# A router that works on raw rows: transposes moved between the mixer's last pieces, the token's norm applied in the logits

## The diff under test

The router now multiplies raw rows of x. `wr`, the router's weights, is multiplied once by the norm's gain and scale (`Af`); the shift's part, a sum over the shift times `wr`, is made once and added to the bias row. The token's factor `rstd` enters where the logits leave PSUM. TensorE transposes each quarter of x as soon as it is there: quarters 0 and 1 between the pieces `wo1`, `wo2` and `wo3`, quarters 2 and 3 after `wo3`; ScalarE (three quarters) and VectorE (the last) copy them out unscaled. The scaled rows `xn2` for the gather are made by ScalarE after the softmax's exponentials. The first round of the selection reads the probabilities from PSUM, and expert 0's ranks are used without the copy to `cur`.

```diff
@@ -126,7 +126,7 @@
 
 PIECES = ([f"ada{u}" for u in ADA_FIRST] + names("n1_", 4) + names("uf", 2) + names("dfta", 4) + names("dftb", 2)
           + with_ada(names("v", 4) + names("b", 4) + names("c", 4) + names("ga", 4) + names("gb", 4))
-          + names("wf", 4) + names("wc", 4) + names("wo", 4) + names("n2_", 4)
+          + names("wf", 4) + names("wc", 4) + ["wo0", "wo1", "n2_0", "wo2", "n2_1", "wo3", "n2_2", "n2_3"]
           + ["rt", "lg", "pt", "pm"]
           + names("n3_", 4) + names("qa", 2) + ["kc", "ks", "vs", "kw", "vw", "hp", "za0", "hk", "za1", "kcT", "vcn"]
           + names("qb", 2) + names("kb", 2) + names("vb", 2) + names("zb", 2)
@@ -394,10 +394,13 @@
         assert routing.at <= pm.at
         ysb = pm(T)
         prob = pm(TT * NE).rearrange("p (t e) -> p t e", t=TT)
+        wrb = pm(KT * NE).rearrange("p (k e) -> p k e", k=KT)
+        wrsum = pm(NE)
         pp = pm((NE + 1) * 4).rearrange("p (e t c) -> p e t c", e=NE + 1, t=TT)
         cur = pm(4)
         ahead_at = ARENA - KT * 32 - NE - 2 * SLOT
-        assert pm.at <= ahead_at
+        sqjunk = gaT[:, 4:8, :]
+        assert pm.at <= min(ahead_at, ga_at + 4 * T)
         e_ahead = [arena[:, ahead_at:ahead_at + SLOT], arena[:, ahead_at + SLOT:ahead_at + 2 * SLOT], x_moe]
 
 
@@ -535,7 +538,7 @@
         r_lg, r_exp, r_prob, r_sel = sem("r_lg"), sem("r_exp"), sem("r_prob"), sem("r_sel")
         e_rep, e_gath, e_xe, e_selTp, e_selT = (sem(n) for n in ("e_rep", "e_gath", "e_xe", "e_selTp", "e_selT"))
         e_sel, e_xg, e_xeTp = sem("e_sel"), sem("e_xg"), sem("e_xeTp")
-        x1_sq = sem("x1_sq")
+        x1_sq, wr_set, r_base = sem("x1_sq"), sem("wr_set"), sem("r_base")
         gate_y_set, x2_sq, xg_done, w_sq = sem("gate_y_set"), sem("x2_sq"), sem("xg_done"), sem("w_sq")
         x4_sq, xm_sq, n_hi, y_hi = sem("x4_sq"), sem("xm_sq"), sem("n_hi"), sem("y_hi")
         e_sil, e_gu, e_hTp, e_hT = (sem(n) for n in ("e_sil", "e_gu", "e_hTp", "e_hT"))
@@ -964,7 +967,7 @@
 
             pool.wait_ge(x1_sq, 4)
             root_of_quarters().then_inc(n_rstd, 1)
-            pool.wait_ge(n_xn, 2)
+            pool.wait_ge(n_rstd, 2)
             pool.wait_ge(mod_done, 4)
             for j in range(4):
                 rows_ = slice(32 * j, 32 * j + 32)
@@ -1140,26 +1143,33 @@
                 for h in range(4):
                     high.ahead(C1AT[f"{nm}{h}"])
 
-            act.wait_ge(n_rstd, 1)
-            act.wait_ge(n_xn, 1)
+            def turned_piece(h):
+                i = AT[f"n2_{h}"]
+                piece(act, i)
+                nc.scalar.copy(xTm[:, 2 * h:2 * h + 2, :], G(i).rearrange("p (k t) -> p k t", k=2)).then_inc(g_free[i % 4], 1)
+
             for h in range(4):
+                if h >= 1:
+                    turned_piece(h - 1)
+                if h >= 2:
+                    nc.scalar.drain()
                 act.wait_ge(x1_done, h + 1)
                 c = slice(256 * h, 256 * h + 256)
                 for t in range(TT):
-                    o = square(xn1[:, t, c], x[:, t, c], ssq4[:, 4 * t + h:4 * t + h + 1])
+                    o = square(sqjunk[:, 2 * (h % 2) + t, :], x[:, t, c], ssq4[:, 4 * t + h:4 * t + h + 1])
                 o.then_inc(x1_sq, 1)
-            for h in (1, 3):
-                i = AT[f"n2_{h}"]
-                piece(act, i)
-                for m in range(2):
-                    k = 2 * h + m
-                    o = nc.scalar.activation(xTm[:, k, :], G(i)[:, m * T:m * T + T], ACT.Identity,
-                                             bias=mod[:, 24 + k:25 + k], scale=Af[:, k:k + 1])
-                o.then_inc(g_free[i % 4], 1)
+            nc.scalar.activation(spare[:, 0:2], neghalf, ACT.Exp)
             act.wait_ge(r_lg, 1)
             for t in range(TT):
                 nc.scalar.activation(ex[:, t, :], lg[:, t, :], ACT.Exp, bias=negmax[:, t:t + 1],
                                      accum_out=rsum[:, t:t + 1]).then_inc(r_exp, 1)
+            act.wait_ge(n_rstd, 2)
+            act.wait_ge(x1_done, 4)
+            for t in range(TT):
+                o = nc.scalar.activation(xn2[:, t, :].rearrange("p (j c n) -> p j c n", j=4, c=2),
+                                         x[:, t, :].rearrange("p (j n c) -> p j c n", j=4, c=2), ACT.Copy,
+                                         scale=rstd[:, t:t + 1])
+            o.then_inc(n_xn, 1)
             with act.Fori(0, NE) as e:
                 act.wait_ge(e_gath, e + 1)
                 nc.scalar.copy(xg, psum[:, 3, 0:T]).then_inc(e_xg, 1)
@@ -1563,19 +1573,31 @@
             pe.wait_ge(conv_done, 4)
             for h in range(4):
                 cols3(AT[f"wc{h}"], 0, f"wc{h}", (convH, convL))
+            def turn_piece(h):
+                pe.wait_ge(x1_done, h + 1)
+                i = AT[f"n2_{h}"]
+                bank_free(pe, i)
+                for m in range(2):
+                    for t in range(TT):
+                        o = nc.tensor.transpose(G(i)[:, m * T + t * P:m * T + t * P + P],
+                                                x[:, t, 256 * h + m:256 * h + 256:2], ident)
+                o.then_inc(g_ready, 1)
+
             for h in range(4):
                 rows3(AT[f"wo{h}"], 0, f"wo{h}", xs, counted=z_done if h == 0 else None)
-
-
-            pe.wait_ge(n_xn, 2)
-            turn_x(AT["n2_0"], xn2)
-            taken(pe, *range(AT["n2_0"], AT["n2_0"] + 4))
-            pe.wait_ge(in_moe, 16 * 4)
+                if h >= 1:
+                    turn_piece(h - 1)
+            pe.wait_ge(wr_set, 1)
+            mm(psum[:, 5, 0:NE], ones, wrsum).then_inc(r_base, 1)
+            turn_piece(3)
+
             i = AT["rt"]
             bank_free(pe, i)
             for m in range(2):
                 for j in range(4):
                     k = 4 * m + j
+                    if k % 2 == 0:
+                        taken(pe, AT[f"n2_{k // 2}"])
                     o = mm(G(i)[32 * j:32 * j + 32, 0:T], wr[:, k, :], xTm[:, k, :], m == 0, m == 1)
             o.then_inc(g_ready, 1)
             i = AT["lg"]
@@ -1658,6 +1680,7 @@
                                ysb[32 * j:32 * j + 32, :])
                 o.then_inc(e_sc, 1)
 
+            pe.wait_ge(n_xn, 2)
             expert(0)
             with pe.Fori(1, NE) as e:
                 expert(e)
@@ -1938,14 +1961,10 @@
                 v.tensor_tensor(d[:, 1, ks, :], pair(G(i)), d[:, 0, ks, :].bitcast(F32),
                                 ALU.subtract).then_inc((g_free if l is None else g3_free)[i % 4], 1)
 
-            def normed(k, xn):
-                dve.wait_ge(n_rstd, k + 1)
+            def normed(xn):
+                dve.wait_ge(n_rstd, 1)
                 for t in range(TT):
-                    d, src = xn[:, t, :], x[:, t, :]
-                    if k == 1:
-                        d = d.rearrange("p (j c n) -> p j c n", j=4, c=2)
-                        src = src.rearrange("p (j n c) -> p j c n", j=4, c=2)
-                    o = v.tensor_scalar(d, src, rstd[:, t:t + 1], None, ALU.mult)
+                    o = v.tensor_scalar(xn[:, t, :], x[:, t, :], rstd[:, t:t + 1], None, ALU.mult)
                 o.then_inc(n_xn, 1)
 
             def pair(ap):
@@ -1971,7 +1990,7 @@
                 v.tensor_scalar(subg[:, l, :], subg[:, l, :], 1.0 - LAM_INIT[l], None, ALU.mult)
             v.drain()
             v.tensor_reduce(lamsum, lamprod.rearrange("p l c n -> p (l c) n"), AX_X, ALU.add).then_inc(lam_s, 1)
-            normed(0, xn1)
+            normed(xn1)
             dve.wait_ge(lam_e, 1)
             for l in range(LAYERS):
                 v.tensor_tensor(lamneg[:, l:l + 1], lamexp[:, 2 * l + 1:2 * l + 2], lamexp[:, 2 * l:2 * l + 1], ALU.subtract)
@@ -2067,25 +2086,30 @@
                                 gate_m[:, c].unsqueeze(1).broadcast_to([P, TT, 256]), ALU.mult).then_inc(g_free[i % 4], 1)
                 v.drain()
                 v.tensor_tensor(x[:, :, c], x[:, :, c], mt, ALU.add).then_inc(x1_done, 1)
-
-
-            normed(1, xn2)
-            for h in (0, 2):
-                i = AT[f"n2_{h}"]
-                piece(dve, i)
-                for m in range(2):
-                    k = 2 * h + m
-                    o = v.tensor_scalar(xTm[:, k, :], G(i)[:, m * T:m * T + T], Af[:, k:k + 1], mod[:, 24 + k:25 + k],
-                                        ALU.mult, ALU.add)
-                o.then_inc(g_free[i % 4], 1)
+                if h == 0:
+
+                    dve.wait_ge(in_moe, 16 * 4)
+                    v.tensor_tensor(wrb, wr[:, :, 0:NE], mod[:, 24:32].unsqueeze(2).broadcast_to([P, KT, NE]), ALU.mult)
+                    v.drain()
+                    v.tensor_reduce(wrsum, wrb.rearrange("p k e -> p e k"), AX_X, ALU.add)
+                    v.tensor_tensor(wr[:, :, 0:NE], wr[:, :, 0:NE], Af.unsqueeze(2).broadcast_to([P, KT, NE]), ALU.mult)
+                    v.drain().then_inc(wr_set, 1)
+
+
+            dve.wait_ge(r_base, 1)
+            v.tensor_tensor(brow, psum[:, 5, 0:NE], brow, ALU.add)
```

(37 more changed lines are left out.)

## The program it belongs to

```python
x = x + gate_m[:, None, :] * mix_out            # mix_out = z @ w_o
h2 = modulate(rms_norm(x, g_norm_moe[l]), shift_f, scale_f)
...
# rms_norm: x * rsqrt(mean(x*x) + eps) * g;  modulate: h * (1 + scale) + shift
# expert_choice_moe, 16 experts, cap = 32 tokens for each:
logits = einsum('bsd,de->bse', h, w_router) + b_router
probs = softmax(logits, axis=-1)
vals, idx = top_k(swapaxes(probs, 1, 2), cap)
xe = h[idx]
a = xe @ w_gate_e;  u = xe @ w_up_e             # 1024 x 2048 for each expert
y = (silu(a) * u) @ w_down_e * vals             # added back at idx
```

## Baseline

| | |
|---|---|
| median of 3 runs | 2204.26 us (2202.93 to 2204.53) |
| profiled execution | 2204.55 us, span 2202.8 us |
| busy share of the span | PE 79%, PEld 57%, DVE 36%, ACT 29%, POOL 4% |
| chain that ended last | PE 51%, DMA 38%, DVE 5% |
| expert matmuls (L1393, 128x32 weights) | 534.3 us busy, 281.0 idle before them, mostly for DMA of the ring |
| mean DMA rate from 380 to 1130 us | 428 GB/s |
| first reload of a ring slot after the router | issued at 306.51 us |

### Profiler output for the unedited kernel

One profiled execution on the slowest core, in us unless ns is written; L12 is line 12 of the kernel. 1 busy time (PEld: TensorE's weight loads), 2 busy tenths in 40 slices (PEclk: granted clock), 3 DMA queues, 4 the chain that ended last, 5 costly groups with the idle time before them and its releaser, 6 DMA issues.

```text
span 2202.8 us, 32667 instructions
## 1 busy us (share of the span) xinstructions
PE 1738.9 (79%) x13392; PEld 1261.2 (57%) x13392; DVE 802.5 (36%) x1579; ACT 637.9 (29%) x1128; POOL 79.6 (4%) x133
## 2 busy tenths in 40 slices
PE   6999966565665666656555899879989998999998
PEld 3789921111121221112111799878879987989996
DVE  3364621111101111111100657665655545565553
ACT  2334310000000000000000456635644334654333
POOL 2000010000000000000000200100100000000000
PEclk8999977888878777787878899999989999989999
DMA  9886779999999999999999653316164544145540
GB/s 350 296 286 231 287 286 428 428 429 428 428 428 429 428 428 428 429 429 428 428 428 421 213 192 116 96 68 225 26 224 154 191 164 148 40 154 163 190 167 26
DMA packets 152998, 613.54 MB, mean 279 GB/s; under 512 B 8816, under 2 KB 62138, under 8 KB 128312
## 3 DMA queue, kind: packets, MB, share of 16 engines
q1 hardware_dynamic: 148928, 604.47, 69.7%
q0 software_dynamic: 3200, 7.14, 1.1%
q10 hardware_dynamic: 760, 0.39, 0.1%
HBM read 610.88 MB, written 5.03 MB: 280 GB/s over the span
## 4 chain that ended last, share of the span: by engine, by line
PE 51%; DMA 38%; DVE 5%; issue 3%; ACT 2%; DVEq 1%; POOL 1%; SPq 0%; ACTq 0%; POOLq 0%
PE psum L1393 49%; DMA ring<-in_w_down_e 18%; DMA ring<-in_w_up_e 18%; DVE ring_r L685 2%; PE psum L1475 1%; DMA ring<-in_w_in 1%; DMA x<-in_x 1%; PE psum L1721 1%; ACT arena L1046 0%; DVE arena L2271 0%; ACT ring_r L676 0%; DVEq L2265 0%; POOL stat L924 0%; DVE arena L2405 0%; POOL stat L927 0%
## 5 line engine op out<-in xcount | busy, mean ns | idle before, releaser
L1393 PE MATMUL psum<-ring,arena 128*32 128x512 f32 (+2 forms) x4314 | 534.3, 639 | 281.0 <-DMA ring<-in_w_up_e 129.5
L1393 PE MATMUL psum<-xR_r,ring_r 128*128 128x256 f32 x4416 | 561.4, 287 | 5.4 <-DVE xR_r L1931 3.4
L1393 PEld LDWEIGHTS psum<-xR_r,ring_r 128*128 128x128 f32 x4416 | 540.7, 193 | 16.7 <-issue 9.5
L1393 PEld LDWEIGHTS psum<-ring,arena 128*32 128x32 f32 x4314 | 153.7, 133 | 627.9 <-DMA ring<-in_w_up_e 209.6
L685 DVE TENSOR_TENSOR ring_r<-ring,ring_r 128x1024 fp32r<-128x1024 f32 (+2 forms) x332 | 377.7, 1173 | 255.1 <-ACT ring_r L676 254.7
L676 ACT CAST ring_r<-ring 128x1024 fp32r<-128x1024 f32 (+2 forms) x332 | 319.2, 1006 | 441.3 <-PE psum L1393 421.2
L1393 PE MATMUL psum<-arena 128*128 128x256 f32 (+7 forms) x1270 | 193.6, 387 | 26.4 <-DVE arena L2148 9.9
L2145 DVE TENSOR_TENSOR arena<-arena,psum 128x512 f32<-128x512 f32 x16 | 16.9, 1054 | 474.1 <-PE psum L1393 474.1
L1393 PE MATMUL psum<-ring_r,xR_r 128*128 128x256 f32 (+3 forms) x1344 | 176.5, 289 | 10.6 <-DVE xR_r L1909 6.1
L1393 PEld LDWEIGHTS psum<-ring_r,xR_r 128*128 128x128 f32 x1344 | 166.8, 195 | 14.2 <-issue 5.0
L1393 PE MATMUL psum<-ring_r,arena_r 128*128 128x512 f32 (+1 forms) x912 | 170.6, 349 | 2.1 <-DVE mt L2509 2.1
(11 more groups left out here) (242 smaller groups left out, 941.2 us busy)
## 6 DMA issues: line engine op xcount, KB each, us to landing
ring<-in_w_gate_e SPq DMA_DIRECT2D x64, 2048.0 KB, 25.9
ring<-in_w_down_e SPq DMA_DIRECT2D x63, 2048.0 KB, 26.4
ring<-in_w_up_e SPq DMA_DIRECT2D x62, 2048.0 KB, 24.8
ring<-in_w_in SPq DMA_DIRECT2D x30, 2048.0 KB, 12.3
ring<-in_w_ada SPq DMA_DIRECT2D x12, 2048.0 KB, 9.6
ring<-in_w_gate SPq DMA_DIRECT2D x22, 1024.0 KB, 5.5
ring<-in_w_up SPq DMA_DIRECT2D x22, 1024.0 KB, 8.5
ring<-in_w_down SPq DMA_DIRECT2D x10, 2048.0 KB, 7.8
```

What stands on the lines that cost most here:

```text
L1393: return nc.tensor.matmul(o, l, r, start=s, stop=e)
```

## On the chip

The kernel needs nearly the same time, 0.43% less.

| | before | changed |
|---|---|---|
| median of 10 runs | 2204.76 us (2202.93 to 2208.48) | 2196.26 us (2191.66 to 2201.79) |
| ratio to before | | 0.9957, 95% interval 0.9945 to 0.9969 |
| profiled execution, its span | 2204.55, 2202.8 us | 2195.71, 2193.9 us |
| busy PE, DVE, ACT | 1738.9, 802.5, 637.9 us | 1742.0, 800.6, 640.4 us |
| idle of the expert matmuls, for the ring's up weights | 129.5 us | 127.7 us |

A forecast was written before the change was run, and what follows sets the result against it. The prediction took the stream of expert weights, waiting for expert 0 to use its first slot, as the bound, not an engine. It summed 8.3 + 0.7 - 1.0 = 8.0 us and expected 2196.5 us, range 2194.0 to 2200.0.

The forecast's parts named there:

- any lead of expert 0 is kept one for one: Expert weight stream: bringing expert 0 forward brings the whole stream forward equally, up to the 15 us of the DMA gap.
- From the last quarter of x to the logits' maximum 12.35 us become 4.0: Router chain: transposes, copies, router matmuls, fold, combining and handovers take an estimated 4.0 us, which removes 8.3 us.
- The root came 2.9 us after the quarter: Norm before the router: the root is ready about 2.9 us after the last quarter of x, in time for the logits.
- 0.7 us from reading the probabilities in PSUM and using expert 0's ranks directly: Selection: dropping the 0.41 and 0.17 us copies saves 0.7 us with their handovers.
- Two woven sets of transposes push the mixer's end out by 1.0 us: Mixer's last matmuls: two sets of four transposes between them cost 1.0 us, counted against the gain.
- The gap has over 6 us left, so nothing is capped: DMA's idle gap before expert 0: over 6 us remain after the 8.0 us gain, so the load stream does not cap it.
- the sum: Whole change: 8.3 us from the router chain plus 0.7 from dropped copies minus 1.0 for woven transposes, 8.0 us gained.

## Review

### Why the prediction was right

2196.5 us was forecast, and 2196.26 measured. The main cause of the outcome: the chain from the mixer's output projection to expert 0's first matmul became 8.3 us shorter, and DMA stood idle in that time with its ring full (49 and 75 GB/s from 290 to 300 and from 300 to 310 us before, against 428 in the stream), so that the whole stream of expert weights, which bounds the next 900 us, started at least that much earlier. It is shown by putting the length back elsewhere: the changed kernel with eight more selection rounds (8.5 us of VectorE's work) took 2206.50 us beside 2206.81 of the kernel before, a ratio of 0.9999 (0.9987 to 1.0011). That the time met the forecast to 0.2 us is luck in part: the ratio's interval is over 5 us wide, and a term of the clock that was left out came in twice, with opposite signs (last point).

Point by point:

- *The loads, not an engine, bound the experts, and any lead of expert 0 is kept one for one.* Right, from the first reload of a slot on. Counted from the first matmul of the output projection that waited for `z`, the first reload came 10.1 us earlier after the change, expert 1's up weights 9.6 and the last down unit of expert 15 9.7. In both kernels the loads ran at 428 GB/s from 380 to 1130 us, and no stretch of them made up for the idle one. By the Trainium skill, in "DMA: Bandwidth & Descriptors", section Specifications, the fabric's ceiling is 435 GB/s, by which an idle stretch of this queue can't be caught up later; the trace agrees, with its 428 GB/s.
- *From the last quarter of x to the logits' maximum 12.35 us become 4.0.* Right: 3.92 us. The parts missed on both sides: four transposes took 0.74 us (0.5 forecast), the copy of the transposed quarter 0.69 (0.7), the copy of the router's result 0.44 (0.43), the fold that sums up the logits 0.60 (1.01, its time before, when the granted clock was 0.51; it was 1.00 now), the combining 0.38 (0.4), and matmuls and handovers the other 1.07 (1.0). The root came 2.9 us after the quarter, as forecast, and the logits were there 0.5 us later. With the root put back ahead of the last transposes, the first expert matmul came 3.7 us later, the stream of weights 3.1, and the ratio was 0.9971 (0.9958 to 0.9984), so by the trace the root's place alone makes about a third of the gain.
- *0.7 us from reading the probabilities in PSUM and using expert 0's ranks directly.* From the maximum to the first expert matmul 14.10 us became 13.25, so 0.85. Of that 0.2 is the clock: the two transposes of the probabilities took 0.61 us at a granted clock of 0.50 before and 0.40 at 1.00 after.
- *Two woven sets of transposes push the mixer's end out by 1.0 us.* Right: 22.91 us instead of 21.96 from the first projection matmul to the last quarter, 0.95. What the prediction did not ask is whether the weaving is needed. With all transposes after the last piece the first expert matmul came 0.8 us earlier still, with a ratio of 0.9944 (0.9923 to 0.9964): twelve transposes took 1.60 us and hid behind VectorE's last quarter. The two kernels can't be told apart by time.
- *The gap has over 6 us left, so nothing is capped.* Right. With softmax and selection left out, expert 0 started another 8.7 us earlier and the stream only 6.2, then without a break at 428 GB/s.
- *Not in the sum:* TensorE's clock. Expert 0's first unit, the 2 MB of weights whose use frees the first slot, took 3.71 us before (granted clock 0.50, the 1.2 GHz level) and 1.98 after (1.00, 2.4 GHz), so the first reload came 1.7 us earlier than the chain alone gives. In the profiled execution about as much went back at the other end, where the last unit and scatter took 4.8 us (granted clock 0.70 and 0.50) instead of 3.1 (1.00). So that 8.0 us were forecast and 8.0 found behind the experts, counted from the same matmul of the projection, is luck: two terms of 1.7 us, both missing from the sum, cancelled in that execution. By the ratio the gain is 9.5 us, with an interval of 6.8 to 12.1 that holds 8.0 and 10.0 alike. No run separates the clock's share: with eight more rounds the first unit was back at 3.71 us too.

What stays open: the kernel before with six and with seventeen spare matmuls in TensorE's waits had ratios of 0.9976 and 0.9974, about 5 us faster, though in its traces expert 0's first unit stayed at 3.70 us and the stream moved by 0.7 and 0.3 us. Both traces come from the long end of their runs, the second longest of ten and the longest of nine. The change also alters what TensorE does in this stretch, so a part of its 9.5 us could be of that kind. It can't be much that is independent of the chain's length, as the changed kernel with eight more selection rounds has the same matmuls and kept 0.3 us of it, with an interval of about 2.6 us to either side.

### What to carry to other kernels

Look for a stretch in which the transfers that bound the next stage stand still because their buffers are full: the chain to the first release of a buffer is then worth its full length, up to the idle time of DMA, however little of the span it fills. To test such a reading, put the saved time back in another place of the same chain. Take a factor that is the same for a whole row out of the chain, if what follows is linear, and let it enter where the result leaves PSUM: it then only has to be ready by then.

### What the runs showed of the hardware

- Spare matmuls shortly before expert 0 did not bring forward the rise of TensorE's clock. In the kernel before, TensorE took up work again at 298.68 us and its granted clock was 0.50 until about 307.9; after the change it did so at 289.88 and had 1.00 by 294. Six or seventeen spare matmuls (4.4 us busy in the selection's wait for the six) left the first unit at 3.70 us and its granted clock at 0.50. Without weaving the first unit took 3.54 us, 0.8 us earlier in the chain than in the changed kernel, where it took 1.98. What sets it was not settled. The Trainium skill says in "TensorE: Matmul & The Clock Gate", section What's actually happening, that the number of slow matmuls at a start differs from run to run of one kernel; no run here shows one kernel twice in a trace, so this is neither borne out nor refuted.
- After standing still, DMA had its first data within about 1 us of the issue at 295.99 (229 GB/s in 296.5 to 297.0, nothing in the half microsecond before), went on with 229 and 131 GB/s in the next two half microseconds and 262 in 298 to 299, and reached 410 GB/s in 299 to 300: the restart costs over a microsecond of the stream at once, which is part of the 6.2 us.
- The profiled executions of eight kernels reached the same point of the mixer between 253.0 and 257.2 us, with nothing changed ahead of it, and ran 985.0 to 989.7 us behind the experts. Single traces of such a program are compared from a mark near the change, not from the span's start.
